# One layer of a streaming encoder on eight cores: the u chunks of the first tile and their spatial products move into the retention blocks of the second tile

## The diff under test

In blocks 4 to 7 of each pair TensorE does one u chunk of the first tile between sv and attention, and the chunk's four spatial products behind the attention. These products go into the same bank as the u chunk and wait until VectorE has read the chunk (`dve_ug`); the chunks of the second tile stay behind the blocks. VectorE scales the u chunk (`u_scaled`) ahead of the next block's v, and gates the spatial products (`spatial`) behind the next block's scores; ScalarE's gelu and GpSimd's product (`gated`) move with them. The rotary scratch is four deep in place of three. Some casts, sums and norms of pairs 0 and 1 are issued at other points, and the order of a few DMAs changes. The remaining edits, to ScalarE's and GpSimd's order of casts, follow those shown.

```diff
@@ -372,6 +372,12 @@
                 return act_fin, 8 * (T // 2) + k + 1
             return dve_fin, (8 * (T // 2) if T < NT - 2 else 8 * (T - NT // 2 + 1)) + k + 1
+        def ug(e):
+            return scrA[:, 3 + e % 2] if e < 4 else scrA[:, e % 2]
+        def sgate(e):
+            return scrA[:, 5] if e < 4 else scrA[:, 3 + e % 3]
         def raw_gates(T):
...
@@ -454,8 +460,8 @@
                             r.then_inc(pe_qk, 1)
                             banks.free[b] = (act_sw, e + 1)
                             head = 8 * t + 4 * w + h
-                            if i == 1 and head in (2, 9, 15):
-                                sums(*{2: ("n1", 2), 9: ("n1", 3), 15: ("n3", 0)}[head])
+                            if i == 1 and head in (1, 11):
+                                sums("n1", 2 + head // 11)
                             if i > 1 and head == 6:
                                 sums("n3", 2 * i - 2)
                             if i > 1 and head == 11:
@@ -482,7 +488,9 @@
                         r = pe.matmul(ps(b), wple[:, k, d * 128:(d + 1) * 128], p_of(T, k), start=(k == 0), stop=(k == 1))
                     r.then_inc(pe_p, 1)
                     banks.free[b] = (dve_gp, 8 * T + d + 1)
-                    if T == 0 and d == 1:
+                    if T == 0 and d == 0:
+                        sums("n3", 0)
+                    if T == 0 and d == 2:
                         spread("n3", 0)
...
@@ -569,6 +577,32 @@
             def middle(i):
+                def u_heads(e):
+                    E, t, ks = 8 * i + e, e // 4, slice((e % 4) * 128, (e % 4 + 1) * 128)
+                    w = unit(i, "u")
+                    b = bank(("u", E))
+                    r = eight(b, lambda k: w[:, k, ks], lambda k: TG[:, t, k, :])
+                    r.then_inc(pe_u, 1)
+                    banks.free[b] = (dve_ug, E + 1)
+                def spatial(e):
+                    E, t, ks = 8 * i + e, e // 4, slice((e % 4) * 128, (e % 4 + 1) * 128)
+                    if e < 4:
+                        b = banks.at[("sg", E)] = banks.at[("u", E)]
+                        pe.wait_ge(dve_ug, E + 1)
+                    else:
+                        b = bank(("sg", E))
+                    pe.wait_ge(dve_sn, 8 * i + 4 * t + 4)
+                    if E == 0:
+                        pe.wait_ge(dve_cst, 3)
+                    for c in range(4):
+                        r = pe.matmul(psum[:, b, c * 128:(c + 1) * 128], svn(4 * t + c)[:, ks], wsTb[:, ks], start=True, stop=True)
+                    r.then_inc(pe_sg, 1)
+                    banks.free[b] = (dve_s, E + 1)
                 by_token(i, 0, "v", pe_v, dve_v)
                 kt_scores(8 * i)
                 for j in range(8):
@@ -576,7 +610,11 @@
                     by_token(i, j, "g", pe_g, dve_gs)
                     state_update(G)
                     by_token(i, j, "sv", pe_sv, act_sv)
+                    if j >= 4:
+                        u_heads(j - 4)
                     attend(G)
+                    if j >= 4:
+                        spatial(j - 4)
                     if j < 7:
                         by_token(i, j + 1, "v", pe_v, dve_v)
...
@@ -589,26 +627,10 @@
                         banks.skip(5)
                     if i == 0 and j == 1:
                         sums("n1", 1)
-                u = unit(i, "u")
-                for t in range(2):
-                    for k4 in range(4):
-                        e = 8 * i + 4 * t + k4
-                        ks = slice(k4 * 128, (k4 + 1) * 128)
-                        b = bank(("u", e))
-                        r = eight(b, lambda k: u[:, k, ks], lambda k: TG[:, t, k, :])
-                        r.then_inc(pe_u, 1)
-                        banks.free[b] = (dve_ug, e + 1)
-                        if (t, k4) == (0, 2):
-                            y_transpose(8 * i + 7)
-                        b = bank(("sg", e))
-                        pe.wait_ge(dve_sn, 8 * i + 4 * t + 4)
-                        if e == 0:
-                            pe.wait_ge(dve_cst, 3)
-                        for c in range(4):
-                            r = pe.matmul(psum[:, b, c * 128:(c + 1) * 128], svn(4 * t + c)[:, ks], wsTb[:, ks],
-                                          start=True, stop=True)
-                        r.then_inc(pe_sg, 1)
-                        banks.free[b] = (dve_s, e + 1)
+                for e in range(4, 8):
+                    u_heads(e)
+                    spatial(e)
+                y_transpose(8 * i + 7)
             def outproj(i):
...
@@ -892,14 +914,14 @@
                 if e % 8 == 0:
                     dve.wait_ge(rot_in[t], 16 * (i + 1))
                 dve.wait_ge(pe_qk, E + 1)
-                if E >= 3:
-                    dve.wait_ge(dve_qk, E - 2)
-                dve.tensor_tensor(out=scrA[:, e % 3], in0=ps(banks.at[("qk", E)]), in1=rot(t, 0), op=ALU.mult).then_inc(dve_m1, 1)
+                if E >= 4:
+                    dve.wait_ge(dve_qk, E - 3)
+                dve.tensor_tensor(out=FB(e % 4), in0=ps(banks.at[("qk", E)]), in1=rot(t, 0), op=ALU.mult).then_inc(dve_m1, 1)
             def rot_add(i, e):
                 E = 16 * i + e
                 dve.wait_ge(pool_m2, E + 1)
-                dve.tensor_tensor(out=qkc(e // 8, (e % 8) // 4, e % 4), in0=scrA[:, e % 3], in1=scrA[:, 3 + e % 3],
+                dve.tensor_tensor(out=qkc(e // 8, (e % 8) // 4, e % 4), in0=FB(e % 4), in1=FB(4 + e % 4),
                                   op=ALU.add).then_inc(dve_qk, 1)
             def front(i):
@@ -910,16 +932,16 @@
                     casts(1)
                 for e in range(16):
                     rot_cos(i, e)
-                    if e > 1:
-                        rot_add(i, e - 2)
-                    if i == 0 and e == 10:
-                        casts(2)
+                    if e > 2:
+                        rot_add(i, e - 3)
+                    if i == 0 and e in (8, 11, 14):
+                        casts({8: 2, 11: 3, 14: 4}[e])
                     if i == 1:
                         if e == 2:
                             norm_ms("n1", 2)
                         if 4 <= e <= 7:
                             norm_add("n1", 3, e - 3)
-                        if e == 9:
+                        if e == 10:
                             norm_ms("n1", 3)
                         if 11 <= e <= 14:
                             norm_add("n3", 0, e - 10)
@@ -930,13 +952,12 @@
                             norm_ms("n3", 2 * i - 2)
                     if i and e == 10:
                         n1_scales(2 * i)
-                    if i and e == 12:
+                    if i and e == 13:
                         n1_scales(2 * i + 1)
-                rot_add(i, 14)
-                rot_add(i, 15)
+                for e in (13, 14, 15):
+                    rot_add(i, e)
                 if i == 0:
                     n1_scales(0)
-                    casts(3)
                     small_weights()
                 if i == 1:
                     norm_ms("n3", 0)
...
                     dve.wait_ge(act_rb, T + 1)
+                    if T < NT - 2:
+                        dve.wait_ge(dve_qk, 16 * (T // 2 + 2))
                 dve.wait_ge(pe_z, 8 * T + d + 1)
                 if d >= 3:
...
@@ -977,6 +1000,32 @@
                     dve.wait_ge(pe_o, G - 1)
                 dve.tensor_tensor(out=PT[:, G % 2], in0=ps(banks.at[("sc", G)]), in1=DTm[:, :], op=ALU.mult).then_inc(dve_pt, 1)
+            def u_scaled(i, e):
+                E = 8 * i + e
+                T = E // 4
+                if e % 4 == 0:
+                    dve.wait_ge(row_in[T % 2], row_count("n1", T))
+                dve.wait_ge(pe_u, E + 1)
+                if e % 4 >= 2:
+                    dve.wait_ge(pool_ym, E - 1)
+                dve.tensor_tensor(out=ug(e), in0=ps(banks.at[("u", E)]), in1=rsB[:, T % 2], op=ALU.mult).then_inc(dve_ug, 1)
+            def spatial(i, e):
+                E = 8 * i + e
+                if E == 0:
+                    dve.wait_ge(c_bB, 16)
+                dve.wait_ge(pe_sg, E + 1)
+                if 1 <= e <= 4:
+                    dve.wait_ge(pool_ym, E)
+                if e == 7:
+                    dve.wait_ge(pool_ym, E - 2)
+                ks = slice((e % 4) * 128, (e % 4 + 1) * 128)
+                dve.scalar_tensor_tensor(out=sgate(e).rearrange("p (b i) -> p b i", b=4),
+                                         in0=ps(banks.at[("sg", E)]).rearrange("p (b i) -> p b i", b=4),
+                                         scalar=csc(C_SG + e % 4), in1=bB[:, None, ks].to_broadcast([128, 4, 128]),
+                                         op0=ALU.mult, op1=ALU.add).then_inc(dve_s, 1)
             def small_weights():
...
@@ -1035,6 +1082,8 @@
                     dve.wait_ge(dve_mv, 2 * G + 1)
                     dve.tensor_scalar(out=st3[:, G % 3, 8:9], in0=st3[:, G % 3, 7:8], scalar1=EPS, scalar2=None,
```

(144 more changed lines are left out.)

## What the kernel has to compute

```python
# x (32, 2048, 1024) float32; one layer
z = rmsnorm(x, g_mix) @ w_in                       # 3072 columns
q, k, v, g, u, sv = split(z, 6)                    # 512 columns each
q, k = rotary(q), rotary(k) * 128 ** -0.5          # 4 heads of 128
r = layernorm(chunk_retention(q, k, v)) * ret_norm_g
y_ret = silu(g) * r
svn = layernorm(gelu(sv)) * sg_norm_g              # spatial gating, 128-position blocks, 4 groups
s = einsum('gij,bnjgc->bnigc', masked(w_s), svn) + b_s
y_sg = gelu(u) * s
x = x + concat(y_ret, y_sg) @ w_out
x = x + square(relu(rmsnorm(x, g_ffn) @ w_ff1)) @ w_ff2
x = x + sigmoid(rmsnorm(x, g_ple) @ w_ple_gate) * (p @ w_ple)
out = rmsnorm(x, g_final)
```

## Where the time went without the edit

| | |
|---|---|
| median of three runs | 3126.36 us (3091.12 to 3448.41) |
| profiled execution, its own time | 3119.2 us |
| its span on the slowest core (4) | 3117.5 us |
| TensorE (PE) busy | 2929.4 us, 94% |
| VectorE (DVE) busy | 2136.8 us, 69% |
| ScalarE (ACT) busy | 1488.6 us, 48% |
| GpSimd (POOL) busy | 1213.5 us, 39% |
| mean granted TensorE clock, core 4 | 0.983 |
| chain that ended last | PE 73%, DVE 8%, DMA 7%, issue 6% |

### One profiled run, no edit

How to read it: one execution, slowest core, us unless ns; L and a number is a source line. 1 busy time by engine, 2 the same in 40 slices (tenths; PEclk the granted TensorE clock), 3 DMA queues, 4 the chain that set the end, 5 groups by cost and what they waited for, 6 DMA issues and landing times.

```text
span 3117.5 us, 51647 instructions; the slowest of 8 cores (3081.1 to 3117.5 us)
## 1 busy us (share of the span) xinstructions
PE 2929.4 (94%) x14944; PEld 1375.5 (44%) x14944; DVE 2136.8 (69%) x3353; ACT 1488.6 (48%) x2667; POOL 1213.5 (39%) x1020
## 2 busy tenths in 40 slices
PE   4798998999999999999999999999998999999996
PEld 1443444444444444544445444444344444454443
DVE  5674547676777767676686767777576776767766
ACT  5542346454464364553564544535445446454343
POOL 5531125551255324542165522554225532355223
PEclk8899999999999999999999999999999999999998
DMA  9579983248432655138542484336743367523642
GB/s 286 112 234 268 275 270 69 90 142 268 139 86 95 212 207 134 64 119 264 173 81 82 138 267 136 68 105 172 235 137 64 99 188 227 129 71 109 208 167 88
DMA packets 132319, 489.32 MB, mean 157 GB/s; under 512 B 21712, under 2 KB 50512, under 8 KB 98000
## 3 DMA queue, kind: packets, MB, share of 16 engines
q1 hardware_dynamic: 132048, 486.02, 53.0%
HBM read 412.51 MB, written 73.46 MB: 156 GB/s over the span
## 4 chain that ended last, share of the span: by engine, by line
PE 73%; DVE 8%; DMA 7%; issue 6%; ACT 2%; SPq 2%; POOL 2%; DVEq 0%; POOLq 0%; ACTq 0%
PE ps L667 38%; PE ps L409 30%; DMA ring<-wb 3%; DVE hid L902 1%; DMA out<-xs 1%; DMA xs<-wf 1%; SPq L1966 1%; DVE TG L843 1%; PE ps L482 1%; PE ps L437 1%; DMA wb<-TG 1%; POOL scrA L1800 1%; PE ps L555 1%; ACT sq L1406 1%; DVE sq L815 1%
## 5 line engine op out<-in xcount | busy, mean ns | idle before, releaser
L409 PE MATMUL ps<-TG,ring 128*128 128x512 bf16 x4096 | 933.7, 382 | 24.0 <-DVE scrB L952 14.8
L667 PE MATMUL ps<-TG,ring 128*128 128x512 bf16 x3584 | 787.9, 380 | 21.0 <-DMA ring<-wb 12.3
L409 PEld LDWEIGHTS ps<-TG,ring 128*128 128x128 bf16 x4096 | 397.3, 98 | 487.7 <-issue 44.2
L667 PE MATMUL ps<-hid,ring 128*128 128x512 bf16 x2688 | 586.8, 379 | 0.0
L667 PEld LDWEIGHTS ps<-TG,ring 128*128 128x128 bf16 x3584 | 346.2, 98 | 459.2 <-issue 57.0
L1406 ACT ACTIVATE sq<-xs 128x1024 bf16<-128x1024 f32 x256 | 264.3, 1049 | 351.0 <-PE ps L424 109.6
L1271 DVE TENSOR_TENSOR xs<-xs,ps 128x512 f32<-128x512 f32 x448 | 294.6, 683 | 190.1 <-PE ps L667 188.9
L409 PE MATMUL ps<-ring,TG 128*128 128x512 bf16 x1536 | 370.4, 385 | 33.4 <-ACT ring L1395 8.8
L667 PEld LDWEIGHTS ps<-hid,ring 128*128 128x128 bf16 x2688 | 260.9, 98 | 313.7 <-issue 2.8
L1800 POOL TENSOR_TENSOR scrA<-scrA,TG 128x512 f32<-128x512 f32 x128 | 175.3, 1380 | 212.7 <-ACT scrA L1472 208.0
L1817 POOL TENSOR_TENSOR xs<-xs,scrB 128x512 f32<-128x512 f32 x128 | 196.2, 1550 | 72.1 <-DVE scrB L958 69.3
(11 more groups left out here) (128 smaller groups left out, 3935.6 us busy)
## 6 DMA issues: line engine op xcount, KB each, us to landing
ring<-wb SPq DMA_DIRECT2D x242, 1024.0 KB, 6.0
xs<-wf SPq DMA_DIRECT2D x100, 512.0 KB, 9.8
ring<-wb SPq DMA_DIRECT2D x56, 768.0 KB, 5.4
xs<-xT SPq DMA_DIRECT2D x64, 512.0 KB, 8.6
out<-xs SPq DMA_DIRECT2D x64, 512.0 KB, 10.0
wb<-ring SPq DMA_DIRECT2D x16, 1024.0 KB, 14.2
TG<-ROT SPq DMA_DIRECT2D x16, 512.0 KB, 8.2
wb<-TG SPq DMA_DIRECT2D x32, 256.0 KB, 6.9
```

The lines of the kernel that those rows point to most:

```text
L409: r = pe.matmul(ps(b), lhs(k), rhs(k), start=(first and k == 0), stop=(final and k == 7))
L667: r = pe.matmul(ps(b), lhs(k), rhs(k), start=(first and k == 0), stop=(k == count - 1), skip_group_check=not first)
```

## Forecast, written ahead of the run

The prediction took TensorE to bound the kernel. It set 32 us of new waits against 45 us of savings, so -13 us on a profiled 3119.2, some 3105 us, in a range of 3065 to 3140.

## Measured

The edit cost 1.8% of the run time.

The changed kernel takes 3158.09 us (median of four runs, 3156.38 to 3164.04), the kernel before 3108.92 us beside it (median of four); the ratio is 1.0181, with a 95% interval of 1.0097 to 1.0265, so that the change is a loss of between 1 and 2.7%. The profiled execution takes 3158.48 us, its span is 3156.8 us.

What follows compares the result with a forecast made beforehand.

Steps and rivals of the forecast that it cites:

- The base: Whole kernel: the profiled time of 3119.2 us before the change, from which the forecast subtracted its 13 us.
- TensorE bounds the kernel and only its idle time can move: Whole kernel: TensorE is busy for 2929.4 of 3117.5 us, so only its idle 188 us can move.
- the u chunk's blocks wait about 1 us each, 32 us in all: Four blocks of eight pairs: spatial products wait for VectorE's scaling of the u chunk, adding some 32 us.
- the attention saves 6 us: Blocks with a u chunk: it covers the state copy that attention waited for, saving about half of 11.4 us.
- the deeper rotary scratch gives 9 us at the gate: At the gate: deeper scratch lets VectorE arrive sooner, saving perhaps 9 of 13.0 us of waits.
- moved sums and norms give 10 us: Waits for the sums: moving norm additions and sums saves perhaps 10 of 19.6 us.
- earlier casts in pair 0's front give 12 us: Pair 0's front: casting v, g and sv earlier saves perhaps 12 of 18.1 us of waits for those weights.
- casts behind the residual additions 8 more: Residual additions: moving casts behind them may save 8 us more, called a guess.

Runs made afterwards that it cites:

- the three edits together: Changed kernel with the last cast early, the casts of units 7 to 9 back and the spatial products behind the next block's scores: 3111.83 us, ratio 1.0046.

## Review

### Why the prediction was wrong

The forecast was 13 us less; measured was a ratio of 1.0181, and 63 us more in the mean span of the cores (3148.8 against 3085.5, the latter without two cores that were late in the execution profiled before). The main cause is double. In pair 0, which lost 32 us, casts of weights that were moved behind other work held up the loads behind them: with these casts back in their old places, and the spatial products issued later, all but 2 us of the 32 were gone, some 5 of them by the products. In pairs 1 to 7, which lost 31.6 us, the spatial products waited for VectorE's scaling of the u chunk whose bank they share: with the products issued later alone, 27 us were gone.

The base was off as well: the 3119.2 us from which the forecast set out are the time of a core that waited 18.7 us for weights of later pairs, where four of the others did not wait at all, and without the two late cores the longest span was 3090.9.

*That TensorE bounds the kernel and only its idle time can move* was right: with the same matmuls it was busy for 2929.4 us before, and in the kernels profiled since for 2913.1 to 2928.1 where the core shown kept its clock and up to 2958.3 where it did not.

*That the u chunk's blocks wait about 1 us each, 32 us in all*, was right, and so was its reading from the timeline: the last statistics of sv against the end of u chunk and attention. Core 4 showed 27.9 us in 32 waits. That the size came out so well is in part luck: in the block read above the attention ends 0.44 us behind the u chunk where the forecast's times leave it 0.07, and the products start 0.25 us behind the end of the scaling where it has none, two terms that nearly cancel; and the wait of 6.8 us before matmuls whose bank the attention's output still held was not in it. With the products issued behind the next block's scores, nothing else changed, the blocks went from 9.66 to 8.67 us and pairs 1 to 7 from 2583.9 to 2556.7 us in the mean of the cores.

*That the attention saves 6 us* was right: its waits went from 11.4 to 5.0 us.

*That the deeper rotary scratch gives 9 us at the gate* was wrong. On core 0 VectorE's idle time ahead of the rotary additions fell from 31.2 to 9.1 us, but TensorE's wait at the gate went from 14.9 to 17.7. The gate waits for the front's last addition (the change adds a wait of VectorE for it, 1.0 us in six), and more buffers do not bring the last head's swap and product earlier; that this is why was not tried apart.

*That moved sums and norms give 10 us* was wrong: on core 0 the waits for the sums in pairs 1 to 7 went from 15.7 to 14.0.

*That earlier casts in pair 0's front give 12 us, and casts behind the residual additions 8 more*, is the step that failed by most: 20 us less were forecast, and pair 0 lost 32. The first saved 8.8 us of waits for weights on core 4, but the last rotary product of the front then stood behind a cast of 4.06 us on GpSimd, and the state update waited 9.3 us that it had not waited before; the middle of pair 0 ended where it had. The second was a guess without a row, and looked at the wrong end: a cast is not only work that delays the additions behind it, it is what a staging (the DMA that brings a later unit's float32 weights) and a write-back wait for. Unit 9 cast behind the output projection put the stagings one cast later, and TensorE waited 22.28 us on core 4 in place of 11.63 before the second half of the feed-forward part; with the casts of units 7 to 9 put back alone it waited 9.77. The last unit, cast at 460.52 in place of 423.28, held its write-back, and SyncE's program has pair 1's first load of weights behind that: issued at 461.94 in place of 433.76, for which TensorE waited 21.4 us (15.7 in the mean of the cores). With that cast alone put early this wait halved, to 8.3 in the mean, and the mean span fell by 8 us. With the casts of units 7 to 9 back and the last one early (and the products issued later) the first copy of the gate factors, which marks the end of pair 0 in pair 1's front, came at 502.4 us in the mean of the cores, against 522.4 in the changed kernel and 490.4 before; with the remaining casts of the feed-forward part and the norm among them back as well it came at 492.1, and the ratio to before was 1.0044 (1.0021 to 1.0067).

The Trainium skill says in "Trainium Architecture — The Big Picture", section "Inside one NeuronCore", that each engine has its own instruction stream and that they meet only through semaphores. This trace agrees, and shows the price: 37.2 us by which a cast moved in VectorE's stream became 28.2 us by which a load moved in SyncE's.

### What to carry to other kernels

Before a cast or copy is moved "out of the way" of an engine, follow what its result releases, down to the queue that issues transfers in order: here the load that waited belonged to a later stage and had nothing to do with the cast but its place in the program. Where two products share a bank, put as much other matmul work between them as the reader's chain takes (here 1 us); behind the next block's scores the shared bank cost no wait, and only in the last block of a pair, which has none behind it, did one of about 1 us stay. And price the stage that runs once as carefully as the one that repeats: pair 0 alone lost 32.0 us, the seven pairs behind it 31.6.

### What the runs showed of the hardware

A late transfer costs more than the wait. Core 4 after, by stretches (busy us of each engine, granted clock, DMA share, GB/s): the feed-forward part's end, and the 16 matmuls behind the 10.83 us wait for pair 1's weights.

```profile
438.00:459.00 21.00, 20.89 (x97) 9.49 (x97) 5.19 (x8) 4.10 (x7) 3.10 (x2) 1.00 0.39 131
470.60:476.20 5.60, 5.56 (x21) 2.22 (x22) 0.00 (x0) 2.11 (x2) 0.00 (x0) 0.64 1.00 292
```

The granted clock is 1.00 in the first stretch, and 0.64 in the mean of the second, so that it lay at the lower of its two levels, 1.2 GHz, for most of it; TensorE had idled before it fell. The 16 matmuls took 5.59 us, where eight of the same shape take 1.89 at the full clock, so 3.8 for 16. The Trainium skill, "TensorE: Matmul & The Clock Gate", section "HAM oscillation — how this bites in real kernels", says that a wait for a DMA lets the clock be throttled so that the work behind it starts cold; this trace agrees.

Not expected either was a granted clock of about 0.81 on some cores while the others kept theirs. Two cores had it, at 0.81 to 0.82, with the casts of units 7 to 9 back (cores 0 and 1), with the products later, and with the three edits together (cores 6 and 7 in both). It did not always cost time: on cores 2 and 4 it took the place of waits, since their wait for the second half of the feed-forward part went from 28.9 and 30.1 us to 0.5 and 0.9, and they came to the end of pair 0 22 us earlier than in the changed kernel; cores 3 and 5, with slower transfers, came 9 and 11 us later. What set the clock off is open, and so is what slowed the transfers.
